# The output gate's projection: between the attention heads, or as a fifth kind in the merge

### What does this kernel compute?

```python
hn = rms_norm(h, mix_norm_g[layer])
proj = hn @ w_in[layer]
u, q, k, v, g_ssm, g_attn = jnp.split(proj, splits, axis=-1)
...
glu = jax.nn.gelu(y_ssm) @ w_ssm_glu[layer]
branch_ssm = glu[..., :D_MODEL] * jax.nn.sigmoid(glu[..., D_MODEL:])
attn = window_attention(q, k, v, attn_sinks[layer])
branch_attn = attn @ w_attn_o[layer]
merged = jax.nn.sigmoid(g_ssm) * branch_ssm + jax.nn.sigmoid(g_attn) * branch_attn
h = h + merged @ w_out[layer]
```

### What does the change do?

The 128 calls of `g_ssm` leave the attention loop, with the copies of their sums to `m_T` and the waits around them. The merge gets them as kind 0 of five: 32 steps a chunk in place of 24, each of the 8 new steps with 12 three-product matmuls and one more pair of operand splits (and of weight splits every fourth step). Sigmoid is taken out of PSUM in place of out of `m_T`. The PSUM banks are shared by kinds in turns of four. The gate's weights use the ring's slots in plain rotation.

```diff
     for c in range(4):
-        add_chunk(("gs", c), cols(w_in, GS0 + c * CH), slot=RING - 1)
...
+        add_chunk(("gs", c), cols(w_in, GS0 + c * CH))
+        add_chunk(("glu", c), cols(w_ssm_glu, c * CH), cols(w_ssm_glu, D + c * CH))
         add_chunk(("ga", c), cols(w_in, GA0 + c * CH))
         add_chunk(("ao", c), cols(w_attn_o, c * CH))
...
         def merge_weights(j):
-            c, i = divmod(j, 6)
-            name = (("glu", c), ("glu", c), ("ga", c), ("ga", c), ("ao", c), ("ao", c))[i]
-            at = slot_of[chunk_of[name]] * CHW + (1, 0, 0, 1, 0, 1)[i] * HALF
+            c, i = divmod(j, 8)
+            name = (("gs", "glu", "ga", "ao")[i // 2], c)
+            at = slot_of[chunk_of[name]] * CHW + (0, 1, 1, 0, 0, 1, 0, 1)[i] * HALF
...
         def merge_rows(s):
-            c, i = divmod(s, 24)
-            if i < 8:
+            i = s % 32
+            if 8 <= i < 16:
                 return gy_T[:, i % 4, :]
-            return hn_T[:, i - 8, META:] if i < 16 else q_T[:, i - 16, :]
+            return q_T[:, i - 24, :] if i >= 24 else hn_T[:, i % 8, META:]
+
+        def mixed(c, kind, g):
+            n = 5 * c + kind
+            return 4 * (n % 2) + g, n // 2 + 1
...
         act_merge:
             weights(0)
-            for s in range(96):
-                act.wait_ge(mix_ready, s - 2) if s >= 3 else None
+            for s in range(128):
+                if s >= 3:
+                    act.wait_ge(mix_ready, s - 2)
                 act.activation(x_high[s % 3], merge_rows(s), ACT.Copy).then_inc(mx_high, 1)
-                if s % 4 == 0 and s // 4 + 1 < 24:
+                if s % 4 == 0 and s // 4 + 1 < 32:
                     weights(s // 4 + 1)
-                c, i = divmod(s, 24)
-                if i == 1:
-                    if c == 0:
-                        act.wait_ge(gs_done, 16)
-                    m = m_T[:, 2 * c:2 * c + 2, :]
-                    act.activation(m, m, ACT.Sigmoid).then_inc(gs_sig, 1)
-                if i == 6:
+                c, i = divmod(s, 32)
+                if i == 10:
                     gates(c, 0)
-                if i == 18:
-                    gates(c, 2)
+                if i == 14:
+                    gates(c, 1)
+                if i == 26:
+                    gates(c, 3)
...
         TensorE, attention loop:
                 def turn_back(half):
                     pe.wait_ge(o_rows, it * 4 + 2 * half + 2 + 2)
-                    pe.wait_ge(gs_done, it * 4 + 3 + half)
...
-                    for n, k in GS_STEPS[i]:
-
-                        if k == 0:
-                            if n == 0:
-                                pe.wait_ge(ring_landed[RING - 1], it * 16 + gs_before + 16)
-                            if n == 2:
-                                pe.wait_ge(gs_done, it * 4 + 1)
-                            else:
-                                pe.wait_ge(at_free, it * 4 + (4 if n == 3 else 2))
-                        ins = pe.matmul(bank[6 + n % 2][:, :], slot(("gs", 0))[:, k, (n // 2) * P:(n // 2 + 1) * P],
-                                        hn_T[:, k, META + (n % 2) * 512:META + (n % 2 + 1) * 512], start=(k == 0), stop=(k == KT - 1))
-                        if k == KT - 1:
-                            ins.then_inc(gs_ready, 1)
...
         TensorE, merge:
-            for s in range(96):
-                c, i = divmod(s, 24)
-                kind, k, kt = (i // 4, i % 4, 4) if i < 8 else (i // 8 + 1, i % 8, KT)
+            for s in range(128):
+                c, i = divmod(s, 32)
+                kind, k, kt = (i // 4 - 1, i % 4, 4) if 8 <= i < 16 else ((0, 0, 0, 3, 4)[i // 8 + (i >= 16)], i % 8, KT)
```

More of the change, by code:

```diff
@@ L357, in build_trunk @@
         mix_drained = sems("mix_drained", 8)
-        gs_ready = sem("gs_ready")
-        gs_done = sem("gs_done")
-        gs_sig = sem("gs_sig")
         gated = sem("gated")
@@ L378, in used_when @@
             return {"u": (pre_ready, NXT + 6 * (c + 1)), "q": (pre_ready, NKV + 4 * (c + 1)),
-                    "gs": (gs_ready, 4 * (c + 1)),
-                    "glu": (mix_ready, 24 * c + 8), "ga": (mix_ready, 24 * c + 16), "ao": (mix_ready, 24 * c + 24),
+                    "gs": (mix_ready, 32 * c + 8), "glu": (mix_ready, 32 * c + 16), "ga": (mix_ready, 32 * c + 24), "ao": (mix_ready, 32 * c + 32),
                     "out": (h_ready, 2 * NTOK)}[kind]
@@ L392, in build_trunk @@
         NKV = NU + 6
[L396 to L400, removed]
         def act_attention(act):
@@ L425, in act_attention @@
                         act.activation(esink[half][:, hs], esink[half][:, hs], ACT.Exp).then_inc(sink_out, 1)
[L426 to L430, removed]
                     if i == 26:
@@ L449, in merge_rows, with part @@
         def merge_rows(s):
-            c, i = divmod(s, 24)
-            if i < 8:
+            i = s % 32
+            if 8 <= i < 16:
                 return gy_T[:, i % 4, :]
-            return hn_T[:, i - 8, META:] if i < 16 else q_T[:, i - 16, :]
+            return q_T[:, i - 24, :] if i >= 24 else hn_T[:, i % 8, META:]
+        def mixed(c, kind, g):
+            n = 5 * c + kind
+            return 4 * (n % 2) + g, n // 2 + 1
+        def part(c, g):
+            return m_T[:, 2 * c + g // 2, (g % 2) * 512:(g % 2 + 1) * 512]
         def act_merge(act):
@@ L465, in gates @@
                 for g in range(4):
[L466 to L471, removed]
-                    else:
[L473 to L476, removed]
+                    b, n = mixed(c, kind, g)
+                    act.wait_ge(mix_ready, 32 * c + {0: 8, 1: 12, 3: 24}[kind])
+                    dst = {0: part(c, g), 1: sg_b[:, g % 2, :], 3: sg_a[:, g, :]}[kind]
+                    if kind == 1 and (g >= 2 or c >= 1):
+                        act.wait_ge(gated, 4 * c + g - 1)
+                    if kind == 3 and c >= 1 and g == 0:
+                        act.wait_ge(merged, 4 * c)
+                    act.activation(dst, bank[b][:, :], ACT.Sigmoid).then_inc(mix_drained[b], 1)
             weights(0)
-            for s in range(96):
-                act.wait_ge(mix_ready, s - 2) if s >= 3 else None
+            for s in range(128):
+                if s >= 3:
+                    act.wait_ge(mix_ready, s - 2)
                 act.activation(x_high[s % 3], merge_rows(s), ACT.Copy).then_inc(mx_high, 1)
-                if s % 4 == 0 and s // 4 + 1 < 24:
+                if s % 4 == 0 and s // 4 + 1 < 32:
                     weights(s // 4 + 1)
-                c, i = divmod(s, 24)
-                if i == 1:
-                    if c == 0:
-                        act.wait_ge(gs_done, 16)
-                    m = m_T[:, 2 * c:2 * c + 2, :]
-                    act.activation(m, m, ACT.Sigmoid).then_inc(gs_sig, 1)
-                if i == 6:
+                c, i = divmod(s, 32)
+                if i == 10:
                     gates(c, 0)
-                if i == 18:
-                    gates(c, 2)
+                if i == 14:
+                    gates(c, 1)
+                if i == 26:
+                    gates(c, 3)
         def newton(dve, link, r, v, tmp):
@@ L546, in weights, with drained @@
                 dve.tensor_tensor(low, raw, high, ALU.subtract).then_inc(mw_low, 1)
-            def part(c, g):
-                return m_T[:, 2 * c + g // 2, (g % 2) * 512:(g % 2 + 1) * 512]
+            def drained(c, kind, g):
+                b, n = mixed(c, kind, g)
+                dve.wait_ge(mix_drained[b], n)
             def gate(c, g):
-                dve.wait_ge(gs_sig, c + 1)
-                dve.wait_ge(mix_drained[g], 2 * c + 1)
+                drained(c, 0, g)
+                drained(c, 1, g)
@@ L554, in gate @@
                 dve.tensor_tensor(part(c, g), part(c, g), sg_b[:, g % 2, :], ALU.mult).then_inc(gated, 1)
             def linear(c, g):
-                dve.wait_ge(mix_ready, 24 * c + 8)
+                b, n = mixed(c, 2, g)
+                dve.wait_ge(mix_ready, 32 * c + 16)
                 dve.wait_ge(gated, 4 * c + g + 1)
-                dve.tensor_tensor(part(c, g), bank[4 + g][:, :], part(c, g), ALU.mult).then_inc(mix_drained[4 + g], 1)
+                dve.tensor_tensor(part(c, g), bank[b][:, :], part(c, g), ALU.mult).then_inc(mix_drained[b], 1)
@@ L561, in attended @@
             def attended(c, g):
-                dve.wait_ge(mix_ready, 24 * c + 24)
-                dve.wait_ge(mix_drained[g], 2 * c + 2)
+                b, n = mixed(c, 4, g)
+                dve.wait_ge(mix_ready, 32 * c + 32)
+                drained(c, 3, g)
                 if 4 * c + g >= 2:
                     dve.wait_ge(merged, 4 * c + g - 1)
-                dve.tensor_tensor(m_tmp[:, g % 2, :], bank[4 + g][:, :], sg_a[:, g, :], ALU.mult).then_inc(mix_drained[4 + g], 1)
-                dve.wait_ge(mix_drained[4 + g], 2 * c + 2)
+                dve.tensor_tensor(m_tmp[:, g % 2, :], bank[b][:, :], sg_a[:, g, :], ALU.mult).then_inc(mix_drained[b], 1)
@@ L568, in attended @@
```

(33 more changed lines are left out.)

### What did one profiled run look like?

One profiled execution on the slowest core, in us unless ns is written; L12 is line 12 of the kernel. 1 busy time (PEld: TensorE's weight loads), 2 busy tenths in 40 slices (PEclk: granted clock), 3 DMA queues, 4 the chain that ended last, 5 costly groups with the idle time before them and its releaser, 6 DMA issues.

```text
span 2876.8 us, 43871 instructions
## 1 busy us (share of the span) xinstructions
PE 2693.4 (94%) x16083; PEld 2314.4 (80%) x16084; DVE 1355.5 (47%) x2698; ACT 879.1 (31%) x1345; POOL 468.0 (16%) x519
## 2 busy tenths in 40 slices
PE   6998869999999999989999999999998999998994
PEld 4665547777778887959999999999998999997993
DVE  3133313333356663444665466564645565664444
ACT  2101022322345551312342333332323233432223
POOL 1455410000000000231111111211111111111100
PEclk9999979989989999969999999999999999999997
DMA  5301110000001113067898898997887889987853
GB/s 149 89 23 30 30 37 1 15 15 2 12 30 45 44 59 118 30 250 246 281 346 285 267 336 306 312 339 233 289 273 248 306 301 309 353 300 237 266 175 126
DMA packets 246057, 511.48 MB, mean 178 GB/s; under 512 B 31505, under 2 KB 63761, under 8 KB 245970
## 3 DMA queue, kind: packets, MB, share of 16 engines
q1 hardware_dynamic: 203664, 445.23, 43.7%
q0 software_dynamic: 22400, 51.29, 7.2%
q10 hardware_dynamic: 19906, 13.72, 1.8%
HBM read 475.92 MB, written 42.63 MB: 180 GB/s over the span
## 4 chain that ended last, share of the span: by engine, by line
PE 92%; DVE 3%; issue 2%; ACT 1%; DMA 1%; ACTq 1%; SPq 0%; DVEq 0%; POOL 0%; POOLq 0%
PE bank L1306 35%; PE bank L1940 5%; PE bank L1336 4%; PE bank L1337 4%; PE bank L1338 4%; PE bank L1221 4%; PE bank L1845 4%; PE bank L1988 3%; PE bank L1990 3%; PE bank L1989 3%; PE bank L1929 3%; PE bank L1809 3%; PE bank L1863 2%; PE bank L1962 2%; PE bank L1328 2%
## 5 line engine op out<-in xcount | busy, mean ns | idle before, releaser
L1306 PEld LDWEIGHTS bank<-arena,ring 128*128 128x128 f32 x4096 | 514.3, 192 | 14.3 <-issue 12.0
L1306 PE MATMUL bank<-arena,ring 128*128 128x128 f32 (+2 forms) x4096 | 516.1, 288 | 10.3 <-issue 10.3
L1306 PE MATMUL bank<-arena 128*128 128x128 f32 (+2 forms) x4096 | 512.8, 287 | 0.0
L1306 PEld LDWEIGHTS bank<-arena 128*128 128x128 f32 x4096 | 509.7, 191 | 0.0
L1118 DVE TENSOR_SCALAR arena<-bank,arena 128x192 f32<-128x192 f32 x512 | 189.4, 411 | 360.5 <-PE bank L1306 359.5
L1104 DVE TENSOR_TENSOR lo_arena<-arena,w_hi 128x2048 fp32r<-128x2048 f32 x128 | 292.0, 2281 | 0.0
L945 ACT ACTIVATE w_hi<-arena 128x2048 fp32r<-128x2048 f32 x128 | 242.6, 1895 | 0.0
L1336 PE MATMUL bank<-w_hi,act_hl 128*128 128x512 f32 x512 | 205.4, 401 | 22.2 <-issue 22.2
L1337 PE MATMUL bank<-w_hi,act_hl 128*128 128x512 f32 x512 | 202.3, 395 | 0.0
L1338 PE MATMUL bank<-lo_arena,act_hl 128*128 128x512 f32 x512 | 200.9, 392 | 0.0
L955 ACT ACTIVATE act_hl<-arena 128x384 fp32r<-128x384 f32 x128 | 67.0, 524 | 417.1 <-DVE arena L1133 417.1
(11 more groups left out here) (338 smaller groups left out, 4076.0 us busy)
## 6 DMA issues: line engine op xcount, KB each, us to landing
ring<-in_w_up_dram SPq DMA_DIRECT2D x128, 1024.0 KB, 7.3
arena<-in_w_up_dram SPq DMA_DIRECT2D x128, 1024.0 KB, 6.7
arena<-in_w_down_dram SPq DMA_DIRECT2D x128, 1024.0 KB, 5.9
ring<-in_w_in_dram SPq DMA_DIRECT2D x15, 1024.0 KB, 5.5
arena<-in_x_dram SPq DMA_DIRECT2D x16, 512.0 KB, 8.9
ring<-in_w_ssm_glu_dram SPq DMA_DIRECT2D x8, 512.0 KB, 4.4
ring<-in_w_attn_o_dram SPq DMA_DIRECT2D x4, 1024.0 KB, 5.2
ring<-in_w_out_dram SPq DMA_DIRECT2D x4, 1024.0 KB, 5.2
```

The costliest lines, as they stand in the source:

```text
L1306: ins = pe.matmul(bank[u % 4][:, a * PASS:a * PASS + rows], up_chunk(2 * m + k // 4)[:, k % 4, f:f + P], x_T[:, k, 0:rows], start=(k == 0) ...
```

### How fast was the old version?

| what | before |
|---|---|
| time, median of 3 | 2884.51 us (2849.25 to 2884.70) |
| the profiled execution's own time, and its span | 2878.74 us, 2876.8 us |
| attention, 414 to 826 us of the span | 412 us, mean granted clock 0.91 |
| merge, 826 to 1090 us | 264 us, mean granted clock 0.98 |
| TensorE matmul busy, whole span | 2693.4 us (94%) |
| L1940, the projection calls in attention | 256 passes, 145.6 us busy |
| L1988, L1989, L1990, the merge's matmuls | 384 each; 151.8, 149.7, 150.8 us busy |
| L575 on VectorE, L481 on ScalarE in the merge | 96 each, 1224 and 1060 ns |

### Did it help?

Change in run time: +20.8%.

The changed kernel took 3461.68 us (3457.31 to 3474.47) against 2878.89 us before (the median of four executions, 2849.25 to 2884.70): 1.208 times as long, 95% interval 1.203 to 1.212. Its profiled execution took 3461.2 us, span 3459.4 us, so the two spans differ by 582.6 us.

| stage | before, us | after, us | difference |
|---|---|---|---|
| up to the first score matmul | 416.1 | 408.3 | -7.8 |
| attention | 414.1 | 469.2 | +55.1 |
| merge | 265.4 | 354.3 | +88.9 |
| router and placing of the rows | 193.0 | 191.6 | -1.4 |
| experts, 32 passes | 1550.1 | 1998.2 | +448.1 |

The account below looks back on a forecast made before the run. TensorE's instruction stream was taken to bound attention and merge. Merge +88 us and attention +64 us gave +152 us, about 3036 us, shaded to 3030 us, 8 times in 10 between 2935 and 3060.

Parts of the forecast that it names:

- The merge's price: Merge: 32 added steps of 12 matmuls at 0.228 us, 2.74 us a step, 88 us, all on the path.
- Attention without calls: Attention: nearly all at 1.2 GHz once the 128 calls go, 476 us against 412, so +64 us.
- estimated 8 us a trip: Attention: time for turn-backs and ends of trips, added to 128 x 3.47 = 444 us of tiles, giving 476 us.
- The sum: Whole kernel: 88 us of merge plus 64 us of attention, +152 us, about 3036 us, shaded to 3030.
- The strongest other side: Attention: call-free tiles hold 2.4 GHz, giving back 110 us against 88 of merge; about 2860 us; within 2% had 0.15.

### Why was the prediction wrong?

The main cause of the measured outcome: the change moved the code of the expert loop, and lengthened it by 3 instructions, so that TensorE fetched the loop's instructions again in every pass. That is 448 of the 583 us by which the profiled executions differ. It is shown from both sides. The kernel before with 64 instructions put in ahead of the loop that wait for something long done, and nothing else changed, went from 2879 to 3304 us and from 65 to 318 packets of instructions; the changed kernel with its loop brought back to the old place and length went from 3462 to 3075 us and from 321 to 69 packets, its experts from 1998.2 to 1556.2 us (1550.1 before).

Point by point:

- **The merge's price.** Forecast: 32 steps of 12 matmuls at 0.228 us, 88 us. Measured: 88.9 us. The splits on ScalarE and VectorE stayed hidden, as their slack in the profile before said.
- **Attention without calls.** Forecast: half clock nearly throughout, tiles of 3.47 us, 476 us in place of 412, +64. Measured: a granted clock of 0.50 but for 3.3 us, tiles of 3.47 us, 469.2 in place of 414.1, +55.1. The mechanism was right and the size 9 us too large: 7 of them in the estimated 8 us a trip for turn-backs and ends of trips, which took 25 us over 444 in place of 32, and 2 in where the stage before was taken to begin and end. That the clock is the reason, and not a longer chain of waits, is shown by putting the calls back on top of the changed kernel, unused: attention fell from 469.2 to 398.7 us at a clock of 0.94, and the median time from 3075 to 3020 us.
- **The sum, the step that failed.** The forecast took 88 + 64 us, merge and attention, for the whole difference, and said 3030 us. It put the experts at nothing, without a reason: it assumed that a stage whose instructions the diff leaves alone keeps its time. The experts grew by 448 us, which had no term and no rival, and the range ended at 3060. With the loop's place and length restored the kernel took 3075 us, 12 us of them in the added waits (this stretch took 203.1 us in place of 191.6), so for the two stages it did reason about, the sum was near.
- **The strongest other side.** It was put at 2860 us, for call-free tiles at full clock. They were not, but for the 3.3 us just named.

Could the profile before have told? In its trace 28 of 31 passes of the expert loop ran without an instruction packet, while two late ones had 9 each and took 61.3 and 62.6 us where other passes of their kind took 46.0. Each had a stop of 11 us, put down to "issue", ahead of the first product of the down-projection. That was the sign of a loop at its edge. The size of the body, three versions of the up-projection with 128 float32 matmuls of four instructions each, could be counted from the code.

Where the 448 us lie within a pass: 353 are idle TensorE that no engine or transfer shown held, and 94 are TensorE busy for longer with the same matmuls, with the granted clock at 0.90 in place of 0.99, as the long stop of a pass is followed by a stretch at 1.2 GHz. The long stops, 8.5 to 15 us each, stand where a pass has branched over versions of the up-projection that it does not use, some 520 instructions each; the packets seen in one such stop took about 2 us each. That the stops come from the fetches is shown by their coming and going together: the kernel before had two passes that fetched again and two such stops, and with the shorter body it had neither.

Why the edge is so narrow is not settled. A loop that began 1 instruction earlier and ended 2 later against the blocks fetched again in most passes, yet ran four of 31 without a fetch and at the old pace; the kernel before, at its own place, fetched again in two. So near the edge it is decided pass by pass. What decides it, and whether the beginning or the end of the loop counts, is open: no run moved the one without the other.

### What carries over to other kernels?

Before costing a change in code that precedes a hardware loop, count the loop's instructions on its engine: if the body is near what stays on the engine (here one of 1795 sat on the edge, and one of 1271 stayed at a place where 1795 did not), moving it by a few dozen instructions can cost more than the change itself. Padding helped only when place and length were both restored; the shorter body needed no exact place in the one run that tried it. When a stage that the diff leaves alone slows down with idle time put down to "issue", compare the packets of the instruction queue first. And work on TensorE that seems to be in the way may be what holds its clock: price its removal at the clock that the rest gets alone.

### What did the runs show that was not expected?

- A body of 1798 instructions that begins 1 before the old place, against one of 1795 at the old place, was worth 369 us (3443.75 against 3075.22).
- A loop fetching its code lost 15 to 18 us in a pass of 40.5 us, for 8 to 10 packets of 16 KB.
- The kernel whose loop body was cut to 1271 instructions had four times within 2.2 us (2924.94 to 2927.07), while the kernel before, run beside it, spread over 30 us (2859.01 to 2889.03).
- Satisfied waits were not free in a stretch where TensorE waits for VectorE anyway: 121 made it 11.5 us longer and 249 made it 25.9 us longer than in the changed kernel (203.1 and 217.5 against 191.6), about 0.1 us each, and 64 made it 3.8 us longer than in the kernel before (196.8 against 193.0).
- TensorE was shown busy for 458 of 469 us in attention and was granted 0.50 all the same; with the calls put back it was busy for 388 of 399 us and was granted 0.94, and a tile with its call took 2.79 us in place of 3.47 without.
